# The first gate and up stage of a streaming encoder layer with each weight unit loaded in two transfers instead of one

### What is the reference?

```python
x = x + 0.5 * swiglu_ffn(rmsnorm(x, ffn1_norm), ffn1_w_gate, ffn1_w_up, ffn1_w_down)
x = x + hybrid_mixer(rmsnorm(x, mix_norm), w_in, ...)   # chunked attention beside a pooling mixer
x = x + 0.5 * swiglu_ffn(rmsnorm(x, ffn2_norm), ffn2_w_gate, ffn2_w_up, ffn2_w_down)
x = rmsnorm(x, final_norm)

def swiglu_ffn(x, w_gate, w_up, w_down):
    return (jax.nn.silu(x @ w_gate) * (x @ w_up)) @ w_down
```

### What was edited?

All 22 units of the stage with F = 0 come in two transfers of 128 x 1024: gate blocks, counted by a semaphore per slot of their own, `s_wg`, and up blocks, counted by `s_w`. A slot's gate half is issued again once the gate matmuls of the unit eight before have ended (`p_gate`), its up half once the up matmuls have (`p_up`). TensorE waits for each half ahead of the matmuls that read it. The transfer of `poolw` is now issued ahead of unit 22, not of unit 8. All later stages stay as they were.

```diff
@@ gpsimd queue
             e.wait_ge(s_x0[0], 16)
             e.dma_start(out=wr[:, 0, 1024:2048], in_=w_h[0, :, 1024:2048]).then_inc(s_w[0], 16)
             for u in range(1, len(units)):
                 if u == 1:
                     e.wait_ge(s_x0[1], 16)
-                if u == NW:
+                if u < UNITS_IN["gu"]:
+                    if u >= NW:
+                        e.wait_ge(p_gate, u - NW + 1)
+                    e.dma_start(out=wr[:, u % NW, 0:1024], in_=w_h[u, :, 0:1024]).then_inc(s_wg[u % NW], 16)
+                    if u >= NW:
+                        e.wait_ge(p_up, u - NW + 1)
+                    e.dma_start(out=wr[:, u % NW, 1024:2048], in_=w_h[u, :, 1024:2048]).then_inc(s_w[u % NW], 16)
+                    continue
+                if u == UNITS_IN["gu"]:
                     e.dma_start(out=poolw[:].rearrange("p g d -> p (g d)"), in_=poolw_h[:, :]).then_inc(s_pw, 16)
                 if u >= NW:
                     of, value = released(u - NW)
@@ tensor, gate_up
-                    if n > 0:
+                    if F == 0:
+                        e.wait_ge(s_wg[u % NW], 16 * (u // NW + 1))
+                    else:
                         loaded(e, u)
-                    else:
-                        e.wait_ge(s_w0, 16)
                     for c in range(NDC):
                         ...
                     ins.then_inc(p_gate, 1)
-                    if n == 0:
+                    if F == 0:
                         loaded(e, u)
```

More of the change, by code:

```diff
@@ L151, in build_program @@
         s_prm = sem("prm_loaded")
-        s_w0 = sem("first_gate_blocks_loaded")
+        s_wg = [sem(f"gate_blocks_loaded{s}") for s in range(NW)]
         s_const = sem("const_loaded")
@@ L359, in _ @@
             e.dma_start(out=cb[:], in_=cb_h[:, :]).then_inc(s_cb, 16)
-            e.dma_start(out=wr[:, 0, 0:1024], in_=w_h[0, :, 0:1024]).then_inc(s_w0, 16)
+            e.dma_start(out=wr[:, 0, 0:1024], in_=w_h[0, :, 0:1024]).then_inc(s_wg[0], 16)
             e.wait_ge(s_x0[0], 16)
```

### What does the profiler show before the change?

The page is one execution under the profiler, slowest core; times in us unless marked ns, Lnnn a source line. Parts: engine busy times, 40 slices in busy tenths (PEclk is TensorE's granted clock), DMA queues, the critical chain, the costliest instruction groups (busy, mean ns, idle before and its releaser), DMA issues.

```text
span 2352.8 us, 35706 instructions; the slowest of 8 cores (2348.3 to 2352.8 us)
## 1 busy us (share of the span) xinstructions
PE 2315.4 (98%) x12361; PEld 1088.3 (46%) x12361; DVE 937.2 (40%) x1474; ACT 801.2 (34%) x1241; POOL 331.2 (14%) x631
## 2 busy tenths in 40 slices
PE   6999999999999999999999999999999999999998
PEld 2444544444445444544444444454444544445443
DVE  4533462452344423444234542345423453234513
ACT  2323452521245212542125421354213552216411
POOL 1111111111111111111111111111111111111110
PEclk9999999999999999999999999999999999999999
DMA  9999889799996999969999699986999879998596
GB/s 185 178 171 163 157 129 151 116 189 172 163 149 108 193 171 161 146 108 196 172 151 152 112 197 173 157 142 108 198 172 164 139 116 183 158 152 134 81 171 154
DMA packets 97372, 364.35 MB, mean 155 GB/s; under 512 B 11184, under 2 KB 11440, under 8 KB 96176
## 3 DMA queue, kind: packets, MB, share of 16 engines
q0 software_dynamic: 90288, 327.39, 87.6%
q1 hardware_dynamic: 6192, 32.81, 4.1%
q10 hardware_dynamic: 720, 1.86, 0.2%
HBM read 672.59 MB, written 16.78 MB: 293 GB/s over the span
## 4 chain that ended last, share of the span: by engine, by line
PE 94%; DMA 3%; DVE 1%; issue 1%; ACT 1%; DVEq 0%; ACTq 0%; POOLq 0%
PE ps L985 26%; PE ps L899 25%; PE ps L904 25%; PE ps L1024 4%; DMA wr<-w 3%; PE ps L1088 2%; PE ps L1138 2%; PE ps L1035 2%; PE ps L962 2%; PE ps L937 2%; PE ps L966 1%; PE ps L1120 1%; PE ps L1110 1%; PE ps L1012 1%; DMA xres<-x 0%
## 5 line engine op out<-in xcount | busy, mean ns | idle before, releaser
L899 PE MATMUL ps<-hT,wr 128*128 128x512 bf16 x2816 | 666.9, 380 | 19.0 <-DVE hT L826 15.1
L904 PE MATMUL ps<-hT,wr 128*128 128x512 bf16 x2816 | 666.2, 379 | 0.0
L985 PE MATMUL ps<-hid,wr 128*128 128x512 bf16 x2816 | 625.3, 379 | 0.0
L371 POOL DMA_DIRECT2D wr<-w x623 | 328.8, 528 | 1976.0 <-PE ps L904 1027.6
L679 DVE TENSOR_TENSOR hid<-sg,ps 128x512 bf16<-128x512 f32 x330 | 226.7, 687 | 765.3 <-PE ps L904 722.1
L432 ACT ACTIVATE sg<-ps 128x512 f32<-128x512 f32 x330 | 195.3, 596 | 808.0 <-PE ps L899 805.5
L899 PEld LDWEIGHTS ps<-hT,wr 128*128 128x128 bf16 x2816 | 275.6, 98 | 352.5 <-issue 22.4
L904 PEld LDWEIGHTS ps<-hT,wr 128*128 128x128 bf16 x2816 | 275.8, 98 | 333.1 <-issue 1.8
L985 PEld LDWEIGHTS ps<-hid,wr 128*128 128x128 bf16 x2816 | 268.6, 98 | 325.6 <-issue 11.5
L398 ACT ACTIVATE sqr<-xres 128x512 f32<-128x512 f32 x223 | 139.1, 627 | 338.7 <-DVE xres L690 307.4
L690 DVE SCALAR_TENSOR_TENSOR xres<-ps,xres 128x512 f32<-128x512 f32 x128 | 87.7, 686 | 231.5 <-PE ps L985 231.1
(11 more groups left out here) (75 smaller groups left out, 1123.1 us busy)
## 6 DMA issues: line engine op xcount, KB each, us to landing
wr<-w POOLq DMA_DIRECT2D x623, 512.0 KB, 7.7
y<-xres SPq DMA_DIRECT2D x30, 512.0 KB, 12.4
xres<-x SPq DMA_DIRECT2D x7, 2048.0 KB, 15.6
xres<-x SPq DMA_DIRECT2D x2, 512.0 KB, 8.3
xres<-x ACTq DMA_DIRECT2D x2, 512.0 KB, 11.4
etab<-biasT SPq DMA_DIRECT2D x1, 1024.0 KB, 14.5
wr<-w POOLq DMA_DIRECT2D x2, 256.0 KB, 10.3
y<-xres ACTq DMA_DIRECT2D x1, 512.0 KB, 2.8
```

Source lines behind the costliest of these rows:

```text
L371: e.dma_start(out=wr[:, u % NW, :], in_=w_h[source(u)]).then_inc(s_w[u % NW], 16)
L899: ins = e.matmul(bank[b], lhsT=w[:, c, :], rhs=h[:, c, :], start=(c == 0), stop=(c == NDC - 1))
L904: ins = e.matmul(bank[b + 1], lhsT=w[:, NDC + c, :], rhs=h[:, c, :], start=(c == 0), stop=(c == NDC - 1))
L985: ins = e.matmul(bank[6 + d % 2], lhsT=blocks(unit_at["dn", i, f, t // 16])[:, t % 16, :], rhs=hid[:, fc, :], start=(fc == 0), stop=(fc == ...
```

### What were the times without the change?

| | |
|---|---|
| median of 3 runs | 2375.1 us (2373.9 to 2380.32) |
| the profiled execution, its own time | 2354.32 us |
| its span, slowest core | 2352.8 us (cores: 2348.3 to 2352.8) |
| granted TensorE clock, mean of the cores | 0.997 to 0.998 |
| TensorE busy | 2315.4 us, 98% of the span |
| software queue q0 (all the weight units) | 90288 packets, 327.39 MB, 87.6% of 16 DMA engines' span |
| a whole weight unit, from issue to landing | 7.7 us, median of 623 |
| chain that ended last | PE 94%, DMA 3% |

### What happened to the run time?

About level: a run takes 0.31% more time than it did.

| | before | after |
|---|---|---|
| median of 11 runs, same chip | 2375.1 us | 2384.74 us |
| ratio, 95% interval | | 1.0031 [1.0018, 1.0044] |
| the profiled execution's own time | 2354.32 us | 2380.02 us |
| first gate matmul to first down matmul, mean of 8 cores | 82.6 us (81.7 to 84.4) | 89.9 us (88.2 to 91.3) |
| TensorE's waits for weights in that stretch, mean of 8 cores | 3.2 us | 6.1 us |

The kernel is slower by 0.31%, some 7.4 us. The last three rows are read from TensorE's timeline and the granted clock of all eight cores; the clock's loss is each lowered stretch times one minus its level. Without the waits and the clock's loss, 79.2 us are left of it before and 79.1 after, so these two terms account for the growth.

A forecast was written before the change was run, and what follows sets the result against it. TensorE bounds the kernel almost everywhere, the first stage is held by bytes; about 2.5 us off the first wait, mostly asked for again around units 21 and 22, halves charged nothing: 2375.1 - 1.1 = 2374.0 us, range 2369 to 2380.

The forecast's parts named there:

- the price of the halves: First-stage weight transfers: half packets cost in proportion to bytes, judged from opening packets at 0.119 us each; charged nothing.
- The strongest way to be slower: First stage, 21 units: half packets a tenth dearer, 6 to 7 us more loading, about 2381; slower by over 0.3%: 0.08.
- The benefit: Wait before unit 10: earlier start on a half plus moved pooling weights take off about 2.5 us; 1 us left.
- moving the pooling weights: Behind unit 21: some 0.8 us of stream, brings unit 10 forward, but bytes up to unit 22 stay the same.

The follow-up runs named there:

- the execution named with the result: One execution of the kernel before, no edit: one die's four cores at a mean granted clock of 0.813 to 0.821 over its 2833 us; left out of the ratios.

### Why was the prediction wrong?

The changed kernel took 2384.74 us beside 2375.1 us, ratio 1.0031 [1.0018, 1.0044]. The prediction was 2374.0 us, no change that matters, with a range up to 2380.

**What made it slower.** Each half of a weight unit is 128 rows of 4 KB that lie 8 KB apart in memory. Read so, the weights came more slowly, and the 16 landings of a transfer, which are read here as one for each DMA engine, far apart. The stage that the change touches (first gate matmul to first down matmul) is held by the arrival of weights, so it grew from 82.6 to 89.9 us (mean of the cores), and that is the loss. Two runs show it from both sides: with the same two transfers, semaphores and releases, but each half read from one piece of memory, the kernel took 2357.1 us beside 2356.9 (the changed kernel 2365.0 there); and with whole units as before, but read as 4 KB rows 8 KB apart, 2367.6 us. With packed 4 KB rows in whole units it had taken 2356.0 and 2356.3 us beside 2355.7.

**The step that failed** is the price of the halves: "in proportion to bytes, so I charge nothing". It compared the mean packet of the opening (0.119 us for 1.3 KB) with that of the whole kernel (0.365 us for 3.6 KB). Both are right, but the opening is not the full stream: all queues together kept the engines 0.80 busy there (core 7), against 1.04 later. By the packet records (mean of the cores; a packet's size is the bf16 that it writes) the halves of unit 0, which are the same kind of rows, took 0.195 us a packet of 2 KB in the opening, less than half of the 0.403 us of a whole row's 4 KB in the full stream. From 20 to 45 us such a packet took 0.221 us in the changed kernel, 0.228 when it was measured again, and packed rows of the same length 0.210 and 0.212. So a half costs 10 to 13% more than half a whole, about half of it for the length and the rest for the pitch.

**What a mean hides.** From 20 to 45 us the changed kernel received 3.9 MB on the mean of the cores, before 4.2; that would put unit 10 some 1.5 us behind. But TensorE may use a transfer only when the last of its 16 landings is in, and between 62 and 85 us the first and the last were 10.0 us apart, against 2.6 us before. For unit 21, the last of the stage, counted from the first gate matmul, the mean of the landings came 2.5 us later than before (78.7 against 76.2 us), the last landing 7.4 us later (85.7 against 78.3). With whole units the step from packed rows to the 8 KB pitch moved the mean from 78.0 to 76.7 us, that is forward, and the last from 80.0 to 88.5 us. It is the last landings, and not the mean price of a packet, that carry most of the loss.

**The strongest way to be slower**, as the prediction had it, was a half packet costing over half a whole one: a tenth more a unit, 6 to 7 us in all, with 8 chances in 100. The tenth was measured, but that it gives nearly the 7.4 us is in part luck: packed short rows, which cost 4 to 5% more a packet, lost next to nothing, and the changed kernel's mean landing was only 2.5 us late. Landings drifting apart, which made the rest, stood nowhere in the prediction.

**The benefit** was put at 2.5 us at the first wait, of which 1 us should remain, the rest being asked for again around units 21 and 22. With packed rows that is what the halves did: beside whole units (measured on another chip, with the pooling weights not moved) the waits for weights of the first part of the stage fell from 3.5 to 1.9 us, and those at its end rose from 0.5 to 2.0 us. Nothing remained of it: 1.0001 [0.9991, 1.0011]. With strided rows whole units took 2367.6 us and halves 2365.0, 2.6 us less, but the intervals of the two ratios, [1.0028, 1.0063] and [1.0022, 1.0048], overlap. That moving the pooling weights would not count in the end was right as well: alone it gave 0.9983 [0.9961, 1.0004]. Two transfers cut by partitions, with whole 8 KB rows, gave 0.9985 [0.9963, 1.0007], which clears the issues, the semaphores and the number of transfers.

**The granted clock** added to the loss as a follower. A longer wait for weights is often followed by matmuls at 1.2 GHz: before, one core of eight fell to it in the stage (0.2 us on the mean of the cores); when the changed kernel was measured again, on a chip that otherwise kept its full clock, all eight did, 3.2 us on the mean, and with packed halves on that chip five did, 1.1 us. The 3.0 us more than before and the 5.4 us more of waiting (8.6 against 3.2) make the 8.4 us by which that stage was longer than in the profile before. The prediction had no term for the clock.

What stays open: why 4 KB rows 8 KB apart are slow, and which engines lag. The Trainium skill, "DMA: Bandwidth & Descriptors", section "Latency and other measured facts", reports lower rates at large power-of-two row pitches, from 512 KiB to 8 MiB, and takes streams falling together on the same memory channels for the likely reason, unverified. The runs here show a loss of rate at a pitch of 8 KB that all but vanishes at 4 KB, far below the pitches it lists; that would fit its idea, but no run here looked at channels, and no pitch other than these two was tried, so the pitch and the gaps between the rows are not told apart.

### What carries over to other kernels?

Before a transfer is cut, look at what a row of each part is in memory: cutting by columns makes short rows with gaps between them, cutting by partitions or laying each part out in one piece does not. Where the host lays the weights out anyway, a layout in which each half is one piece is free, and here it was worth 8 us to the kernel with halves, though that kernel is then no faster than whole units. And where a stream is the limit, read the last of the 16 landings of a transfer, not the rate.

### What did the runs show of the hardware?

- Rows of 4 KB at a pitch of 8 KB, read by eight cores at once with cast to bf16, kept the DMA engines as busy (106.5 to 107.8% against 103.9%) and brought 5 to 9% fewer bytes in 25 us (3.94, 3.76 and 3.85 MB against 4.13 on the slowest cores). The first and the last landing of a transfer were 9 to 11 us apart between 62 and 85 us. Packed 4 KB rows kept them as busy (106.3 and 107.5%), brought 4.08 to 4.11 MB, and their landings lay hardly further apart than those of whole rows (3 us).
- The same kernel took 2375.1, 2355.7 and 2356.9 us on three occasions, the last two on two different chips. In the changed kernel's profile from the slowest of these, every core of die 1 was granted 0.81 for 15.1 us in nearly every later tile, the cores of die 0 for 4 to 7 us (dies at 2365.3 and 2376.8 us); in the profiles from the others no core was. A level of 0.81 is neither of the two levels of 1.2 and 2.4 GHz. The Trainium skill, "TensorE: Matmul & The Clock Gate", Part 1, tells of a current limiter that takes a whole die to 13/16 under dense matmuls of three cores or more, and holds it there while the load lasts. The level and its being shared by a die agree. That it holds is not what these stretches show, which ended after 15.1 us with the matmuls still dense; the execution named with the result, at a mean of 0.813 to 0.821, comes near it.
- A clock lowered ahead of a wait for weights cost little here: in the changed kernel's profile the cores of die 1 lost 7.4 us of the stage to the clock and waited 4.3 us, those of die 0 lost 1.9 us and waited 7.9 us, and their stages were 90.3 and 89.4 us long. This fits matmuls that, being slower, ask for their weights later and then wait less for them.
